# Post-norms of a two-block transformer kernel: GpSimd adds three of the eight branch tiles to x

## The chip, the cores and the metric

The kernel runs on one core of one Trainium2 chip. A core has five engines that run side by side, each in its own order: TensorE (PE in the profile) for matrix products, VectorE (DVE), ScalarE (ACT), GpSimd (POOL), and SyncE (SP), which issues the DMAs. They wait for each other through semaphores. The metric is the time of one execution on the device in microseconds; the median of three timed runs stands for the kernel.

## What is computed

The reference chains two transformer blocks over x of 512 positions by 1024 channels. The first block has two layers; the second has four sub-layers (a state-space and differential-attention mixer, an MLP, a retention and window-attention mixer, another MLP), each wrapped in the same way. The part that matters here is that wrapping and the MLP inside it:

```python
def rms_norm_2(x, w=None):
    x32 = x.astype(jnp.float32)
    y = x32 * lax.rsqrt(jnp.mean(x32 * x32, axis=-1, keepdims=True) + EPS)
    if w is not None:
        y = y * w.astype(jnp.float32)
    return y.astype(x.dtype)

def sandwich(x, c_act, sublayer, g_pre, g_post, w_mod, b_mod):
    shift, scale, gate = jnp.split(c_act @ w_mod + b_mod, 3, axis=-1)
    h = rms_norm_2(x, g_pre) * (1 + scale[:, None]) + shift[:, None]
    return x + gate[:, None] * rms_norm_2(sublayer(h), g_post)

def squared_relu_mlp(h, w1, w2):
    return jnp.square(jax.nn.relu(h @ w1)) @ w2
```

The sum `x + gate * norm(branch)` in the last line of `sandwich` is what the kernel calls the post-norm; the norm ahead of the sub-layer is the pre-norm. There are four of each.

## The kernel before

Activations lie with channels on the 128 partitions and the 512 positions along a row, so x is eight tiles of 128x512 (`X[:, j, :]`, `x_t` in the profile), one for each 128 channels. The sub-layer's output is in eight tiles `Y[:, j, :]` (`tiles` in the profile).

A matrix product in float32 is made of three passes over numbers split into a high and a low part. A weight tile is fetched raw into `w_raw` (a ring of four, `issue_fetch`, line 185), and GpSimd splits it piece by piece, 128x512 at a time, into `w_high` by a copy (line 207) and `w_low` by a subtraction (line 209). The pieces lie in a ring of four (`HRING`), so the split of piece n waits until TensorE has used piece n-4 (`unit_done`). GpSimd does nothing else in the second block; its queue is the sequence of these splits. `unit` (line 213) takes one weight tile through TensorE in lines 228, 231 and 234. `unit_pair` (line 242) takes two weight tiles at once, one x tile after the other (lines 265 to 267), and is used right after a norm, where the x tiles come one by one; its two weight tiles are four pieces, the whole ring.

A post-norm (`post_norm`, line 1192) goes like this. `scale_out` (line 780) turns the sums of squares of Y into the reciprocal root and spreads it over all partitions in the bank `outs` in PSUM: VectorE line 786, ScalarE line 790, VectorE line 793, TensorE line 310. Then VectorE does two operations for each of the eight tiles: it scales Y by the gain and by `outs` (line 1201, SCALAR_TENSOR_TENSOR, one input in SBUF and one in PSUM), and adds it to x (line 1204, TENSOR_TENSOR, both inputs in SBUF), with a wait between them, since the second reads what the first wrote. After each tile `then` is called. In the first three post-norms that is `square_part` (line 662): ScalarE squares the new x tile (line 670), and TensorE adds its column sums to a bank (line 310, four matrix products), one tile later in TensorE's order. In the last post-norm it is `store` (line 3043): TensorE transposes the tile by four products (line 3052), ScalarE copies it out of PSUM (line 3056), and SyncE writes it to memory (line 3061).

After the first three post-norms comes a pre-norm (line 1163): `scale_out` again, now on the sums of squares of x, then for each tile VectorE line 1177, ScalarE line 1182, VectorE line 1188. Then `unit_pair` starts on the first tile. The order of everything is the order in which the code is written; each engine walks through the same program and keeps its own instructions. In this order the splits of the next pair are called inside `unit_pair`, behind the post-norm and the pre-norm, neither of which has an instruction on GpSimd.

## Time and profile before

| what | value |
|---|---|
| median of 3 runs | 3709.35 us (3705.66 to 3712.0) |
| the profiled execution, its own time | 3711.7 us |
| its span in the trace | 3709.9 us |
| TensorE busy | 3533.9 us, 95% of the span |
| GpSimd busy | 2072.9 us, 56% |
| VectorE busy | 1633.8 us, 44% |
| ScalarE busy | 1018.8 us, 27% |
| chain that ended last, by engine | PE 87%, DVE 7%, ACT 4% |
| post-norm scaling, line 1201 | 32 instructions, 0.74 us each |
| post-norm addition, line 1204 | 32 instructions, 0.69 us each |
| GpSimd's subtraction, line 209 | 1067 instructions, 1.29 us at the median |

The span runs from the first to the last instruction; the execution's own time is 1.8 us longer. In the timeline a row gives the start in us, the duration in us, the engine, the line, and the output and the inputs; what stands in brackets is how long the engine had been idle and what released it. The four post-norms lie at 2575, 2954, 3315 and 3694 us.

### The profile page before, as it was taken

What the parts mean: (1) busy time and instruction counts of PE and PEld (TensorE: products, weight loads), DVE (VectorE), ACT (ScalarE), POOL (GpSimd) and SP (SyncE); (2) the same over time, 40 slices, a digit from 0 to 9 for tenths busy, and PEclk for the clock granted to TensorE, in tenths of its full rate; (3) what the DMA queues carried; (4) which work ended last, traced back from release to release, by engine and by line L of the source; (5) the groups of instructions that cost most, each with busy time, mean ns of one, the idle gap of its engine ahead of it and who ended that gap; (6) DMA issues with size and microseconds to landing.
All of it is one profiled execution on the core that took longest, in us unless ns stands there. A gap on an engine that the chain in (4) does not pass through costs nothing.

```text
span 3709.9 us, 45174 instructions
## 1 busy us (share of the span) xinstructions
PE 3533.9 (95%) x17597; PEld 2768.1 (75%) x17597; DVE 1633.8 (44%) x2485; ACT 1018.8 (27%) x1967; POOL 2072.9 (56%) x2138
## 2 busy tenths in 40 slices
PE   8999998999999999999998999997999899989998
PEld 6777777888777777778886767775888677668886
DVE  3564436755436553476554444234322233233222
ACT  2344224212223341432112454333111133211111
POOL 5444574767554446557764554442666544447664
PEclk9999999999999999999998999998999999989999
DMA  4222233665221214246642222211333222123332
GB/s 139 63 63 63 85 90 95 193 186 161 84 74 56 68 43 118 70 128 185 184 134 70 64 70 63 77 56 53 107 97 91 85 74 57 57 64 91 97 91 74
DMA packets 578940, 345.22 MB, mean 93 GB/s; under 512 B 16047, under 2 KB 562216, under 8 KB 578728
## 3 DMA queue, kind: packets, MB, share of 16 engines
q1 hardware_dynamic: 577432, 340.17, 31.5%
q8 instruction: 141, 2.31, 0.3%
q10 hardware_dynamic: 1296, 2.16, 0.2%
q14 instruction: 71, 0.58, 0.0%
HBM read 340.14 MB, written 2.14 MB: 92 GB/s over the span
## 4 chain that ended last, share of the span: by engine, by line
PE 87%; DVE 7%; ACT 4%; issue 2%; DMA 1%; SPq 1%; POOL 0%; DVEq 0%; ACTq 0%
PE gemm L228 23%; PE gemm L231 23%; PE gemm L234 23%; PE scores L310 6%; PE outs L310 6%; PE scores L1557 1%; PE gemm L265 1%; PE gemm L266 1%; PE gemm L267 1%; DVE x_t L1204 0%; DVE tiles L1201 0%; DVE tiles L1650 0%; ACT tiles L670 0%; PE scores L2354 0%; DMA w_raw<-in_w_in 0%
## 5 line engine op out<-in xcount | busy, mean ns | idle before, releaser
L207 POOL CAST w_high<-w_raw 128x512 fp32r<-128x512 f32 (+1 forms) x1067 | 696.2, 652 | 1521.5 <-PE gemm L234 1163.9
L209 POOL TENSOR_TENSOR w_low<-w_raw,w_high 128x512 fp32r<-128x512 f32 (+1 forms) x1067 | 1388.7, 1302 | 85.4
L228 PE MATMUL gemm<-x_high,w_high 128*128 128x512 f32 x2584 | 716.5, 399 | 24.8 <-ACT tiles L1256 5.0
L231 PE MATMUL gemm<-x_low,w_high 128*128 128x512 f32 x2584 | 695.0, 391 | 0.0
L234 PE MATMUL gemm<-x_high,w_low 128*128 128x512 f32 x2584 | 693.3, 390 | 0.0
L228 PEld LDWEIGHTS gemm<-x_high,w_high 128*128 128x128 f32 x2584 | 475.2, 189 | 133.1 <-issue 21.2
L231 PEld LDWEIGHTS gemm<-x_low,w_high 128*128 128x128 f32 x2584 | 486.3, 188 | 104.9
L234 PEld LDWEIGHTS gemm<-x_high,w_low 128*128 128x128 f32 x2584 | 486.1, 188 | 103.3
L228 PE MATMUL gemm<-split_tiles,w_high 128*128 128x512 f32 (+1 forms) x1456 | 392.0, 390 | 9.6 <-DVE tiles L1647 2.6
L231 PE MATMUL gemm<-split_tiles,w_high 128*128 128x512 f32 (+1 forms) x1456 | 380.5, 382 | 0.0
L234 PE MATMUL gemm<-split_tiles,w_low 128*128 128x512 f32 (+1 forms) x1456 | 378.9, 381 | 0.0
L228 PEld LDWEIGHTS gemm<-split_tiles,w_high 128*128 128x128 f32 x1456 | 263.3, 189 | 71.5 <-issue 7.9
L231 PEld LDWEIGHTS gemm<-split_tiles,w_high 128*128 128x128 f32 x1456 | 268.2, 189 | 53.5
L234 PEld LDWEIGHTS gemm<-split_tiles,w_low 128*128 128x128 f32 x1456 | 267.8, 189 | 52.6
L1866 ACT ACTIVATE work<-gemm 128x512 f32<-128x512 f32 x64 | 38.3, 598 | 480.1 <-PE gemm L234 469.4
L514 ACT ACTIVATE work<-gemm,layer_params 128x512 f32<-128x512 f32 x88 | 68.4, 779 | 288.5 <-PE gemm L234 283.3
L1874 DVE SCALAR_TENSOR_TENSOR work<-gemm,work 128x512 f32<-128x512 f32 x64 | 44.3, 693 | 233.8 <-ACT work L1866 233.8
L310 PE MATMUL scores<-tiles 64*128 64x512 f32 (+6 forms) x564 | 131.2, 498 | 0.7 <-DVE split_tiles L2778 0.7
L1908 DVE TENSOR_TENSOR tiles<-tiles,gemm 128x512 f32<-128x512 f32 x48 | 33.0, 688 | 223.4 <-PE gemm L234 223.3
L310 PEld LDWEIGHTS outs<-work,tiles 128*64 128x64 f32 (+1 forms) x1312 | 96.6, 151 | 46.0 <-issue 33.0
L310 PE MATMUL outs<-work,tiles 128*64 128x128 f32 (+4 forms) x1312 | 124.9, 292 | 2.0 <-ACT work L2361 1.3
L310 PE MATMUL outs<-tiles,mats 128*32 128x128 f32 (+1 forms) x968 | 84.4, 341 | 40.4 <-ACT tiles L670 27.3
(351 smaller groups left out, 3647.5 us busy)
## 6 DMA issues: line engine op xcount, KB each, us to landing
w_raw<-in_mlp_w SPq DMA_DIRECT2D x112, 512.0 KB, 4.0
w_raw<-in_mod_w SPq DMA_DIRECT2D x96, 512.0 KB, 3.8
w_raw<-in_w_in SPq DMA_DIRECT2D x88, 512.0 KB, 3.8
w_raw<-in_f_w_up SPq DMA_DIRECT2D x88, 512.0 KB, 5.0
w_raw<-in_e_w_in SPq DMA_DIRECT2D x48, 512.0 KB, 3.9
w_raw<-in_f_w_down SPq DMA_DIRECT2D x32, 512.0 KB, 4.1
w_raw<-in_o_w_in SPq DMA_DIRECT2D x30, 512.0 KB, 3.9
w_raw<-in_w_branch SPq DMA_DIRECT2D x48, 256.0 KB, 2.6
```

What stands on the lines that cost most here:

```text
L207: me.pool.tensor_copy(WH[:, h, 0:n], W32[:, s, c0:c0 + n]).then_inc(sem["w_rounded"], 1)
L209: me.pool.tensor_tensor(WL[:, h, 0:n], W32[:, s, c0:c0 + n], WH[:, h, 0:n].bitcast(F32), ALU.subtract).then_inc(sem["w_split"], 1)
L228: me.pe.matmul(o, WH[:, h, (k - k0) * cols:(k - k0 + 1) * cols], src(k)[0], start=begin and k == 0, stop=False)
L231: me.pe.matmul(o, WH[:, h, (k - k0) * cols:(k - k0 + 1) * cols], src(k)[1], start=False, stop=False)
L234: mm = me.pe.matmul(o, WL[:, h, (k - k0) * cols:(k - k0 + 1) * cols], src(k)[0], start=False, stop=end and k == K - 1)
L265: me.pe.matmul(G[:, bank, :], wh, hi, start=k == 0, stop=False)
L266: me.pe.matmul(G[:, bank, :], wh, lo, start=False, stop=False)
L267: last = me.pe.matmul(G[:, bank, :], wl, hi, start=False, stop=k == K - 1)
L310: return me.eng.matmul(o, l, r, start=start, stop=stop)
L514: me.act.activation(acc, o, ACT.Identity, bias=c["f_conv_b"][:, tile:tile + 1], scale=kc[1]).then_inc(sem["act_step"], 1)
L1866: me.act.activation(r, G[:, b, :], ACT.Relu).then_inc(sem["act_step"], 1)
L1874: me.dve.scalar_tensor_tensor(h, G[:, b, :], 0.0, r, ALU.max, ALU.mult).then_inc(sem["dve_step"], 1)
```

## The change

Four things are done. `post_norm` takes the next pair's weight tiles as an argument and splits them first, by the new `prepare_pair`, so that these splits stand in GpSimd's queue ahead of the additions below; `unit_pair` then uses the pieces that lie ready, or calls `prepare_pair` itself where nothing was prepared. The eight tiles are taken two at a time: two scalings, then the addition of the first. The addition of the second of each two is GpSimd's for tiles 1, 3 and 5, which waits for VectorE's addition of the tile ahead; for tile 7 it stays with VectorE. And what follows a tile waits for the engine that added it. The last post-norm prepares no pair. Five small functions give each pair's weight tiles a name.

```diff
+        def prepare_pair(me, weights, K):
+
+            raw = [fetch(me, w, K * P, P) for w in weights]
+            step = HWIDE // P
+            me.prepared = []
+            for k0 in range(0, K, step):
+                piece = []
+                for s, landed in raw:
+                    h, rounded, split, done = split_piece(me, s, landed, k0 * P, step * P)
+                    me.raw_free[s] = ("w_split", split)
+                    piece.append((h, split, done))
+                me.prepared.append(piece)
+
         def unit_pair(me, weights, K, src, ready):
 
-            raw = [fetch(me, w, K * P, P) for w in weights]
+            if me.prepared is None:
+                prepare_pair(me, weights, K)
+            pieces, me.prepared = me.prepared, None
...
             if me.act:
-                me.act.wait_ge(sem["dve_step"], ready)
+                me.act.wait_ge(sem[ready[0]], ready[1])
...
-        def post_norm(me, s_, then):
+        def post_norm(me, s_, then, following=None):
 
             gain = MD[:, 24 * s_ + 16:24 * s_ + 24]
+            if following is not None:
+                prepare_pair(me, following, KD)
             spread = scale_out(me, me.squares_read[KD - 1], 1.0, 1e-6)
             if me.dve:
                 me.dve.wait_ge(sem["pe_step"], spread)
-            for j in range(KD):
-                scaled, added = me.tick("dve_step"), me.tick("dve_step")
+            scaled, added = {}, {}
+
+            def gained(j):
+
+                scaled[j] = me.tick("dve_step")
                 if me.dve:
                     me.dve.scalar_tensor_tensor(Y[:, j, :], Y[:, j, :], gain[:, j:j + 1], O[:, 0, :], ALU.mult,
                                                 ALU.mult).then_inc(sem["dve_step"], 1)
-                    me.dve.wait_ge(sem["dve_step"], scaled)
+
+            def added_by_vector(j):
+
+                added[j] = ("dve_step", me.tick("dve_step"))
+                if me.dve:
+                    me.dve.wait_ge(sem["dve_step"], scaled[j])
                     me.dve.tensor_tensor(X[:, j, :], X[:, j, :], Y[:, j, :], ALU.add).then_inc(sem["dve_step"], 1)
-                then(j, added)
+
+            def added_by_pool(j):
+
+                added[j] = ("pool_step", me.tick("pool_step"))
+                if me.pool:
+                    me.pool.wait_ge(sem["dve_step"], added[j - 1][1])
+                    me.pool.tensor_tensor(X[:, j, :], X[:, j, :], Y[:, j, :], ALU.add).then_inc(sem["pool_step"], 1)
+
+            for j in range(0, KD, 2):
+                gained(j)
+                gained(j + 1)
+                added_by_vector(j)
+                (added_by_pool if j < KD - 2 else added_by_vector)(j + 1)
+                then(j, added[j])
+                then(j + 1, added[j + 1])
...
-            post_norm(me, 0, then)
+            post_norm(me, 0, then, mlp_pair(0))
...
                 if me.pe:
-                    me.pe.wait_ge(sem["dve_step"], added)
+                    me.pe.wait_ge(sem[added[0]], added[1])
```

VectorE's order in the first post-norm, before, from the end of `scale_out` on; line 1201 scales a tile and line 1204 adds it to x (the pattern of two goes on to the eighth tile):

```order
L793 RECIPROCAL scales<-scales 128x128 [waits act_step]
L1201 SCALAR_TENSOR_TENSOR tiles<-tiles,modulations,outs 128x512 [waits pe_step]
L1204 TENSOR_TENSOR x_t<-x_t,tiles 128x512 [waits dve_step]
L1201 SCALAR_TENSOR_TENSOR tiles<-tiles,modulations,outs 128x512
L1204 TENSOR_TENSOR x_t<-x_t,tiles 128x512 [waits dve_step]
L1201 SCALAR_TENSOR_TENSOR tiles<-tiles,modulations,outs 128x512
L1204 TENSOR_TENSOR x_t<-x_t,tiles 128x512 [waits dve_step]
```

And with the change, the whole post-norm, where the two lines are 1233 and 1241:

```order
L804 RECIPROCAL scales<-scales 128x128 [waits act_step]
L1233 SCALAR_TENSOR_TENSOR tiles<-tiles,modulations,outs 128x512 [waits pe_step]
L1233 SCALAR_TENSOR_TENSOR tiles<-tiles,modulations,outs 128x512
L1241 TENSOR_TENSOR x_t<-x_t,tiles 128x512 [waits dve_step]
L1233 SCALAR_TENSOR_TENSOR tiles<-tiles,modulations,outs 128x512 x2
L1241 TENSOR_TENSOR x_t<-x_t,tiles 128x512 [waits dve_step]
L1233 SCALAR_TENSOR_TENSOR tiles<-tiles,modulations,outs 128x512 x2
L1241 TENSOR_TENSOR x_t<-x_t,tiles 128x512 [waits dve_step]
L1233 SCALAR_TENSOR_TENSOR tiles<-tiles,modulations,outs 128x512 x2
L1241 TENSOR_TENSOR x_t<-x_t,tiles 128x512 [waits dve_step] x2
L797 TENSOR_SCALAR scales<-outs 128x128 [waits pe_step]
```

The 16 instructions are 13, no addition follows straight behind the scaling that it reads, and three additions are gone.

GpSimd's order at the same place, before: the last three pieces of the pair that follows the first post-norm, and then the first pieces of the unit behind that pair:

```order
L207 CAST w_high<-w_raw 128x512 [waits unit_done,w_landed0]
L209 TENSOR_TENSOR w_low<-w_raw,w_high 128x512 [waits w_rounded]
L207 CAST w_high<-w_raw 128x512 [waits unit_done]
L209 TENSOR_TENSOR w_low<-w_raw,w_high 128x512 [waits w_rounded]
L207 CAST w_high<-w_raw 128x512 [waits unit_done]
L209 TENSOR_TENSOR w_low<-w_raw,w_high 128x512 [waits w_rounded]
L207 CAST w_high<-w_raw 128x512 [waits unit_done,w_landed1]
L209 TENSOR_TENSOR w_low<-w_raw,w_high 128x512 [waits w_rounded]
L207 CAST w_high<-w_raw 128x512 [waits unit_done]
L209 TENSOR_TENSOR w_low<-w_raw,w_high 128x512 [waits w_rounded]
```

With the change, where line 1248 is the addition to x:

```order
L207 CAST w_high<-w_raw 128x512 [waits unit_done,w_landed0]
L209 TENSOR_TENSOR w_low<-w_raw,w_high 128x512 [waits w_rounded]
L207 CAST w_high<-w_raw 128x512 [waits unit_done]
L209 TENSOR_TENSOR w_low<-w_raw,w_high 128x512 [waits w_rounded]
L207 CAST w_high<-w_raw 128x512 [waits unit_done]
L209 TENSOR_TENSOR w_low<-w_raw,w_high 128x512 [waits w_rounded]
L1248 TENSOR_TENSOR x_t<-x_t,tiles 128x512 [waits dve_step] x3
L207 CAST w_high<-w_raw 128x512 [waits unit_done,w_landed1]
L209 TENSOR_TENSOR w_low<-w_raw,w_high 128x512 [waits w_rounded]
L207 CAST w_high<-w_raw 128x512 [waits unit_done]
L209 TENSOR_TENSOR w_low<-w_raw,w_high 128x512 [waits w_rounded]
```

The pair's splits stand where they stood, and three additions are put between them and the next unit's splits, each with a wait for VectorE.

ScalarE's squares of x in the first post-norm, before and with the change (line 670 is 681 there):

```order
L790 ACTIVATE scales<-scales 128x128 [waits dve_step]
L670 ACTIVATE tiles<-x_t 128x512 [waits dve_step] x4
L670 ACTIVATE tiles<-x_t 128x512 [waits pe_step,dve_step] x4
L790 ACTIVATE scales<-scales 128x128 [waits dve_step]
```

```order
L801 ACTIVATE scales<-scales 128x128 [waits dve_step]
L681 ACTIVATE tiles<-x_t 128x512 [waits dve_step]
L681 ACTIVATE tiles<-x_t 128x512 [waits pool_step]
L681 ACTIVATE tiles<-x_t 128x512 [waits dve_step]
L681 ACTIVATE tiles<-x_t 128x512 [waits pool_step]
L681 ACTIVATE tiles<-x_t 128x512 [waits pe_step,dve_step]
L681 ACTIVATE tiles<-x_t 128x512 [waits pe_step,pool_step]
L681 ACTIVATE tiles<-x_t 128x512 [waits pe_step,dve_step] x2
L801 ACTIVATE scales<-scales 128x128 [waits dve_step]
```

The order of the squares is the same; the second, fourth and sixth now wait for GpSimd. SyncE's order has no difference at all, and TensorE's only the semaphore of three waits, in the last post-norm's transposes.

## Rows read from the trace of the kernel before

**Rows 1.** the page, chain by engine; the chain by line, 3690 to 3710 us

```profile
PE 87%; DVE 7%; ACT 4%; issue 2%; DMA 1%; SPq 1%; POOL 0%; DVEq 0%; ACTq 0%
...
by line: DVE x_t L1204 27.7%; DVE tiles L1201 27.2%; PE outs L310 8.2%; PE scores L3052 5.6%; DVE scales L793 4.8%; DVE tiles L1908 3.5%; ACT tiles L670 3.2%; ACT tiles L3056 3.0%; issue 2.3%; ACT scales L790 1.6%; DVE scales L786 1.5%
```

**Rows 2.** timeline, first post-norm: start, duration, engine, line, operands [idle <-releaser]

```profile
2575.03 0.75 DVE L1201 SCALAR_TENSOR_TENSOR tiles<-tiles,modulations,outs 128x512 f32<-128x512 f32 x1 [1.25 <-PE outs L310]
2575.81 0.69 DVE L1204 TENSOR_TENSOR x_t<-x_t,tiles 128x512 f32<-128x512 f32 x1
2576.42 0.74 DVE L1201 SCALAR_TENSOR_TENSOR tiles<-tiles,modulations,outs 128x512 f32<-128x512 f32 x1
2576.54 0.63 ACT L670 ACTIVATE tiles<-x_t 128x512 f32<-128x512 f32 x1 [3.75 <-DVE x_t L1204]
```

**Rows 3.** timeline, end of that post-norm and start of the pre-norm behind it

```profile
2586.22 0.63 ACT L670 ACTIVATE tiles<-x_t 128x512 f32<-128x512 f32 x1 [0.75 <-PE outs L310]
...
2587.62 0.29 DVE L786 TENSOR_SCALAR scales<-outs 128x128 f32<-128x128 f32 x1 [1.44 <-PE outs L310]
...
2591.41 1.41 DVE L1177 SCALAR_TENSOR_TENSOR work<-x_t,modulations,outs 128x512 f32<-128x512 f32 x2 [2.17 <-PE outs L310]
2592.20 1.38 ACT L1182 ACTIVATE x_high<-work,modulations 128x512 fp32r<-128x512 f32 x2 [3.94 <-DVE work L1177]
```

**Rows 4.** line 1204, all and last eight: ns min/median/max, first and last start

```profile
L1204 DVE TENSOR_TENSOR x_t<-x_t,tiles x32: 691/692/693, 2575.8 to 3704.7; 128x512 f32<-128x512 f32 x32
...
L1204 DVE TENSOR_TENSOR x_t<-x_t,tiles x8: 691/692/693, 3695.0 to 3704.7; 128x512 f32<-128x512 f32 x8
```

**Rows 5.** GpSimd: first instruction after the first post-norm; line 209 throughout

```profile
2601.37 0.73 POOL L207 CAST w_high<-w_raw 128x512 fp32r<-128x512 f32 x1 [29.13 <-PE gemm L267]
...
L209 POOL TENSOR_TENSOR w_low<-w_raw,w_high x1067: 452/1287/2414, 11.7 to 3678.8; 128x512 fp32r<-128x512 f32 x171, 128x256 fp32r<-128x256 f32 x5, 128x128 fp32r<-128x128 f32 x2
```

**Rows 6.** timeline, VectorE and GpSimd at once, both with two SBUF inputs

```profile
439.30 0.69 DVE L1650 TENSOR_TENSOR tiles<-tiles 128x512 f32<-128x512 f32 x1
439.36 1.78 POOL L209 TENSOR_TENSOR w_low<-w_raw,w_high 128x512 fp32r<-128x512 f32 x1
...
440.75 0.94 DVE L1814 TENSOR_TENSOR x_low<-tiles,x_high 128x512 fp32r<-128x512 f32 x1 [0.76 <-ACT x_high L1811]
```

**Rows 7.** timeline, VectorE reading PSUM while GpSimd subtracts

```profile
2544.78 1.26 POOL L209 TENSOR_TENSOR w_low<-w_raw,w_high 128x512 fp32r<-128x512 f32 x1
2544.88 0.75 DVE L2440 SCALAR_TENSOR_TENSOR tiles<-tiles,second_params,scores 128x512 f32<-128x512 f32 x1 [1.51 <-PE scores L310]
```

**Rows 8.** timeline, start of the kernel: copies behind transposes; GpSimd releases TensorE

```profile
7.50 0.69 DVE L3119 COPY x_t<-scores 128x512 f32<-128x512 f32 x1 [6.63 <-PE scores L3114]
...
8.35 0.69 DVE L3119 COPY x_t<-scores 128x512 f32<-128x512 f32 x1 [0.16 <-PE scores L3114]
...
14.35 1.77 POOL L209 TENSOR_TENSOR w_low<-w_raw,w_high 128x512 fp32r<-128x512 f32 x1
...
16.18 0.50 PE L265 MATMUL gemm<-x_high,w_high 128*128 128x512 f32 x1 [1.06 <-POOL w_low L209]
```

**Rows 9.** timeline, end of last post-norm; its stores, us to landing last

```profile
3705.44 1.11 PE L3052 MATMUL scores<-mats,x_t 128*128 128x128 f32 x4 [0.27 <-DVE x_t L1204]
3706.59 0.60 ACT L3056 ACTIVATE tiles<-scores 128x512 f32<-128x512 f32 x1 [0.79 <-PE scores L3052]
...
out<-tiles SPq DMA_DIRECT2D x8, 256.0 KB, 2.3
```

**Rows 10.** TensorE timeline: first product of a pair, and where products shorten, twice

```profile
2593.85 0.77 PE L265 MATMUL gemm<-x_high,w_high 128*128 128x512 f32 x1 [2.48 <-DVE x_low L1188]
...
2598.68 0.51 PE L267 MATMUL gemm<-x_high,w_low 128*128 128x512 f32 x1
...
3333.50 0.77 PE L265 MATMUL gemm<-x_high,w_high 128*128 128x512 f32 x1 [2.47 <-DVE x_low L1188]
...
3339.61 0.40 PE L267 MATMUL gemm<-x_high,w_low 128*128 128x512 f32 x1
```

More of the change, by code:

```diff
@@ L555, in up @@
                     if q == 0:
-                        first_two = unit_pair(me, [wcols(a["f_w_up"], l, 0, KD, half * D_FF) for half in range(2)], KD,
+                        first_two = unit_pair(me, up_pair(l), KD,
                                               xs, me.x_ready)
@@ L1161, in modulation, with even_pair, odd_pair, mlp_pair @@
             me.modulated = post
+        def even_pair():
+            return [a["e_w_in_2"][0][:, c0:c0 + P].rearrange("(k p) n -> p k n", p=P) for c0 in (D + 8 * P, D + 12 * P)]
+        def odd_pair():
+            return [a["o_w_in_2"][0][:, c0:c0 + P].rearrange("(k p) n -> p k n", p=P)
+                    for c0 in (3 * D + 4 * P, 3 * D + 5 * P)]
+        def mlp_pair(layer):
+            return [a["mlp_w1_2"][layer][:, q * P:(q + 1) * P].rearrange("(k p) n -> p k n", p=P) for q in range(2)]
+        def mixer_pair(l):
+            return [wcols(a["w_in"], l, 0, KD, n * P) for n in (16, 17)]
+        def up_pair(l):
+            return [wcols(a["f_w_up"], l, 0, KD, half * D_FF) for half in range(2)]
         def pre_norm(me, s_):
@@ L1884, in up @@
                     if q == 0:
[L1885 to L1886 removed]
+                        first_two = unit_pair(me, mlp_pair(layer), KD, xs, me.x_ready)
                     done = first_two[q] if q < 2 else unit(me, w, KD, xs, q % 2)
```

38 lines of the change are left out of this document (16 added, 22 removed).

## The prediction

> **What bounds the kernel now.** The first view to read is the chain of work that ended last. Over the whole span it is TensorE's for 87% and VectorE's for 7% [rows 1], so an edit on VectorE or GpSimd counts only where TensorE waits for it. The second view is therefore the same chain over the last 20 us: there lines 1204 and 1201 carry 27.7% and 27.2% of it [rows 1]. A post-norm is a place of that kind. The third view is the timeline of the first one. The scaling of tile 0 starts at 2575.03 and its addition at 2575.81, 0.78 later, because it waits for the scaling's result; the next scaling starts 0.61 after the addition [rows 2]. That is 1.39 us for a tile, and the eight additions of the last post-norm start over 9.7 us, 1.39 each, every one of them 0.69 long [rows 4]. ScalarE's square takes 0.63 and had been idle 0.75 before the last one [rows 2, 3], so VectorE sets the pace. Counted from the first scaling, the last addition ends at 0.78 + 7 x 1.385 + 0.69 = 11.15 us, the last square starts at 11.19, and at 12.59 `scale_out` goes on [rows 2, 3]. GpSimd meanwhile does nothing: its next instruction starts at 2601.37 after 29.13 us of idle time, so it had been done since 2572.24, 2.8 us before the first scaling [rows 5].
>
> **VectorE's part.** Three of 16 instructions go, and the order changes, so that no addition stands right behind the scaling that it reads. Two scalings that don't depend on each other start 0.67 apart (the pair of line 1177 takes 1.41 for two instructions whose likes take 0.74) [rows 2, 3]. Two tiles then take 0.67 + 0.67 + 0.61 = 1.95 us in place of 2.77. The first addition starts at 1.34 and ends at 2.03; after three such groups (5.85) the addition of tile 6 starts at 7.19, that of tile 7 at 7.80, and it ends at 8.49. VectorE alone would be 2.66 us earlier. About 0.6 of that for each group is the addition that is gone, the rest is the wait that now lies behind other work.
>
> **GpSimd's part.** The trace has no GpSimd addition in place with plain float32 output. The nearest row is its subtraction of two SBUF tiles of the same size, 1.29 at the median [rows 5] and 1.26 in a quiet place [rows 7]; I take 1.28. The hand-over from VectorE's addition to ScalarE is 0.04 (end 2576.50, start 2576.54) [rows 2], and GpSimd to TensorE 0.06 (end 16.12, start 16.18) [rows 8]; VectorE to GpSimd isn't shown, so I take 0.08, between 0.04 and 0.15. The addition of tile 1 then runs from 2.11 to 3.39, that of tile 5 from 6.01 to 7.29.
>
> Here is the place where it can go wrong: both engines read two tiles from SBUF. In [rows 6] VectorE's addition begins at 439.30 and ends at 439.99; GpSimd's subtraction, begun at 439.36, takes 1.78 in place of 1.28, so it ends 1.15 after VectorE's. Then VectorE's subtraction, begun at 440.75 while GpSimd is busy, takes 0.94 and ends 0.55 after GpSimd's end (441.14). They take turns, with an overlap of 0.13. But with one input in PSUM, as line 1201 has, VectorE isn't held: line 2440 starts 0.10 into a GpSimd subtraction and takes its 0.75, and the subtraction takes 1.26 [rows 7]. So the scalings of tiles 2 and 3 go on beside GpSimd, and only the addition of tile 2 must end no sooner than 3.39 + 0.55 = 3.94. By itself it ends at 1.95 + 2.03 = 3.98. It fits, by 0.04 us; each 0.1 us by which GpSimd is later than I take it costs VectorE 0.06 to 0.1, three times in a post-norm.
>
> The Trainium skill ("Perfetto Trace Analysis", Optimizing Scalar/DVE Operations) speaks against the change: since GpSimd and VectorE share an SBUF read port, moving work from one to the other might not help. Its page "SBUF — State Buffer" (Who interferes with whom) is narrower: a VectorE instruction with two SBUF inputs and a reading GpSimd instruction shut each other out for the whole instruction, one with a single SBUF input doesn't take part. By that rule to the letter the addition of tile 2 starts at 3.39 and ends at 4.08, 0.10 late each time, and the sum below would be 0.3 x 4 = 1.2 us smaller. The rows with the overlap of 0.13 decide for me.
>
> **What comes after a tile.** The squares stay in order. That of tile 5 starts at 7.33 and ends at 7.96, that of tile 6 at 8.00 to 8.63, that of tile 7 between 8.53 (addition's end plus 0.04) and 8.67 (ScalarE free), against 11.19. The gain is 2.52 to 2.66, and I take 2.6. ScalarE, idle half the time before, is nearly full at the end, which is what is late next. Everything from there to the pair's first product keeps its length. Three post-norms: 3 x 2.6 = **7.8 us**.
>
> In the last post-norm the follower is four transposes, 1.11 us when alone [rows 9], and now tiles come in twos. How closely such groups follow each other isn't shown there; at the kernel's start the copies behind two groups of four begin 0.85 apart [rows 8]. With 0.85, tiles 1 to 7 start at 3.45, 4.30, 5.40, 6.25, 7.35, 8.20 and 9.05; before, tile 7 started at 11.22 (3705.44 less 3694.22, 0.78 ahead of the first addition) [rows 4, 9]. That is 2.17. With 1.11 tile 7 starts at 10.1 and the gain is 1.1. The copy (0.60) keeps up with either, and the stores land 2.3 after issue [rows 9]; as they now come closer together the last may lose 0.1 or so. I take **2.0 us**, between 1.1 and 2.2.
>
> **The splits put first.** They cost nothing: no GpSimd instruction stands between the old place and the new, so the splits run when they ran, and SyncE's fetches stand in the same order. They have a purpose: behind the additions, they would have waited for VectorE. What is queued behind the three additions is the next unit's split, which waits for the pair's first products and started at 2601.37; GpSimd is done with x at about 2582.3. Also, the additions stand behind the pair's last split, which waits for the sub-layer's last product; it ended 2.8 us before the first scaling and 4.8 before the addition is wanted [rows 5].
>
> **Sum.** 7.8 + 2.0 = 9.8 us. Against the profiled execution (span 3709.9, own time 3711.7) that gives 3701.9; the median of the runs is 2.35 lower, 3709.35, and gives **3699.6**.
>
> **Rivals.** (a) GpSimd's addition takes longer than a subtraction, or starts later. With 1.78 us, as in the held rows, two tiles take 0.08 + 1.78 + 0.55 = 2.41, the last addition ends at 2.03 + 7.23 + 0.61 = 9.87, and a post-norm gains 1.28: 5.1 in all, 3704.2. For it: such additions aren't in the trace, the output type differs, and the maximum of line 209 is 2.41. Against it: its median is 1.29 over 1067 instructions [rows 5]. At 2.2 us nothing would be gained.
>
> (b) The ends of the small terms fall badly. TensorE runs products at half its speed after each norm: 0.63 us long until 2598.68, 4.8 after the pair's first product, and 6.1 after it in the third place, then 0.40 [rows 10]. That is the step from 1.2 to 2.4 GHz. The pairs now start 2.6, 5.2 and 7.8 us earlier, and the rise may come 1.3 us later or sooner after each start; at half speed 1.3 us costs 0.65. All three late, and transposes at 1.11: 7.8 + 1.1 - 2.0 = 6.9, 3702.5. The good ends give 3697.
>
> (c) Slower: GpSimd and VectorE shut each other out in the scalings too, in spite of [rows 7], because the scaling's output goes to the tile's place in SBUF. Then the scaling of tile 2 (1.95) holds GpSimd until 2.56, its addition ends at 3.84, the scaling of tile 3 waits until 3.71 and the addition of tile 2 starts at 4.38. Two tiles take 3.04 us in place of 2.77, the last addition ends at 11.76, and four post-norms lose 2.4: 3711.8. It decides as soon as two tiles take over 2.84 us. Against it are [rows 7], where VectorE's output is in SBUF as well.
>
> **How the numbers follow.** Forecast as worked out, 3697.5 to 3702.5 with the clock's and the runs' own scatter: 0.72. (a) 0.12, (b) 0.12, (c) 0.04. The range holds the forecast, (b) and about half of (a): 3697.0 to 3704.3. What a measurement of this kernel can tell from no change is about 0.2%, 7.4 us, so faster means below 3701.9. Nine tenths of the forecast lie there and some of (b): 0.70. Slower by that much needs more than (c) gives: 0.03. The rest, 0.27, is within it.
>
> **What would show it.** In the changed kernel, line 1233 in twos 0.67 apart; the additions of line 1241 that follow GpSimd's at 0.69 to 0.72; line 1248 twelve times at 1.28, starting 0.04 to 0.15 after VectorE's addition; the last square 8.5 to 8.7 after the first scaling; the last transposes at 9.1. A scaling over 0.75 speaks for (c), line 1248 over 1.4 for (a), and transposes 1.1 apart mean the smaller second term. If all that holds and the time doesn't fall by 8 to 11 us, the cause is downstream: the step of the clock after each pair's first product is the place to look.

## The result and the profile after

The changed kernel takes 3695.8 us at the median of eight runs (3688.74 to 3698.41), the kernel of before in the same session 3706.88 (eight runs, 3703.86 to 3712.0). That is 11.1 us less; the ratio is 0.9967 with a 95% interval of 0.9958 to 0.9976. The forecast was 3699.6 with a range down to 3697.0. Faster was right, 9.8 us was near, and the time is 1.2 us under the range.

The timeline of the first post-norm after the change, which answers to [rows 2] (columns as there; "x2" merges two instructions that follow each other):

```profile
2564.00 1.40 DVE L1233 SCALAR_TENSOR_TENSOR tiles<-tiles,modulations,outs 128x512 f32<-128x512 f32 x2 [1.25 <-PE outs L321]
...
2565.32 0.68 DVE L1241 TENSOR_TENSOR x_t<-x_t,tiles 128x512 f32<-128x512 f32 x1
2565.92 1.40 DVE L1233 SCALAR_TENSOR_TENSOR tiles<-tiles,modulations,outs 128x512 f32<-128x512 f32 x2
...
2566.08 1.28 POOL L1248 TENSOR_TENSOR x_t<-x_t,tiles 128x512 f32<-128x512 f32 x1 [4.87 <-DVE x_t L1241]
...
2567.24 0.68 DVE L1241 TENSOR_TENSOR x_t<-x_t,tiles 128x512 f32<-128x512 f32 x1
...
2567.39 1.19 ACT L681 ACTIVATE tiles<-x_t 128x512 f32<-128x512 f32 x2 [0.73 <-POOL x_t L1248]
...
2568.00 1.28 POOL L1248 TENSOR_TENSOR x_t<-x_t,tiles 128x512 f32<-128x512 f32 x1 [0.64 <-DVE x_t L1241]
```

Two scalings of line 1233 take 1.40 together, 0.66 apart. The addition of tile 0 starts at 1.32 after the first scaling and lasts 0.68, GpSimd's addition starts 0.08 after its end and lasts 1.28, and the addition of tile 2 starts 1.92 after that of tile 0. My working had 1.95, 0.08, 1.28. GpSimd's addition ends at 2567.36, 0.12 after VectorE's next one has started, and that one still takes 0.68: it isn't held. By the 0.55 of [rows 6] it had to end no sooner than 2567.91, and it ended at 2567.92: it fits by 0.01, where the working had 0.04. The Trainium skill ("SBUF — State Buffer", Who interferes with whom) calls the port pair that the two share an exclusive lock. Taken to the letter, as the prediction did, with the lock held for the whole instruction, VectorE's addition would start at 2567.36; the rows differ from that by an overlap of 0.12, where [rows 6] had 0.13.

The end of the same stretch, which answers to [rows 3]:

```profile
2571.07 1.29 DVE L1241 TENSOR_TENSOR x_t<-x_t,tiles 128x512 f32<-128x512 f32 x2
2571.24 1.79 ACT L681 ACTIVATE tiles<-x_t 128x512 f32<-128x512 f32 x3 [0.73 <-POOL x_t L1248]
...
2573.80 0.29 DVE L797 TENSOR_SCALAR scales<-outs 128x128 f32<-128x128 f32 x1 [1.44 <-PE outs L321]
...
2577.59 1.41 DVE L1204 SCALAR_TENSOR_TENSOR work<-x_t,modulations,outs 128x512 f32<-128x512 f32 x2 [2.17 <-PE outs L321]
...
2580.03 0.77 PE L276 MATMUL gemm<-x_high,w_high 128*128 128x512 f32 x1 [2.47 <-DVE x_low L1215]
...
2584.39 0.40 PE L277 MATMUL gemm<-x_low,w_high 128*128 128x512 f32 x1
```

`scale_out` goes on at 2573.80, 9.80 after the first scaling, against 12.59. The last two additions end at 2572.36, 8.36 after the first scaling. Three squares of 0.63 lie in 1.79, so they start 0.58 apart, and the last of them starts at 2572.40, 0.04 behind the last addition. I had let them take 0.63 plus a hand-over. The pair's first product comes at 16.03, against 18.82, which is 2.79 less. The second and third post-norm give the same to 0.01. VectorE's additions over the whole span, with ns minimum, median and maximum, and a row of who waited for them (us, times):

```profile
L1241 DVE TENSOR_TENSOR x_t<-x_t,tiles x20: 678/683/689, 2565.3 to 3681.3; 128x512 f32<-128x512 f32 x20
...
  ACT tiles L681: 14.1, 3
```

The same view for GpSimd's additions:

```profile
L1248 POOL TENSOR_TENSOR x_t<-x_t,tiles x12: 1268/1277/1286, 2566.1 to 3679.6; 128x512 f32<-128x512 f32 x12
...
  ACT tiles L681: 5.8, 8
```

Twenty additions are VectorE's and twelve GpSimd's, each of these 1.27 to 1.29. ScalarE waited eight times for GpSimd's, 0.73 each: it is the follower, and still has room. The last post-norm, which answers to [rows 9]:

```profile
3677.07 3.49 PE L3102 MATMUL scores<-mats,x_t 128*128 128x128 f32 x16 [0.23 <-POOL x_t L1248]
3677.50 6.51 SPq L3111 DMA_DIRECT2D out<-tiles  x8
...
3680.93 1.81 PE L3102 MATMUL scores<-mats,x_t 128*128 128x128 f32 x12 [0.37 <-POOL x_t L1248]
3681.62 1.75 ACT L3106 ACTIVATE tiles<-scores 128x512 f32<-128x512 f32 x3 [0.39 <-PE scores L3102]
```

Sixteen transposes (four tiles) follow each other for 3.49 us from 3677.07, 0.87 for each tile; the last twelve (three tiles) take 1.81, 0.60 for each. From the first scaling (3673.66) to the end of the span it is 13.54 us, against 15.68: 2.14 less.

Behind that number two things changed that pull in opposite directions. The busy times of its stretches show them, first two of the changed kernel and then one of before (behind POOL stand the granted clock of TensorE, the DMA share and GB/s):

```profile
3673.66:3680.50 6.84, 4.54 (x20) 3.62 (x20) 6.84 (x11) 2.14 (x4) 3.45 (x3) 0.54 0.23 67
3680.50:3683.40 2.90, 1.88 (x13) 1.26 (x12) 1.53 (x3) 2.48 (x5) 0.37 (x1) 1.00 0.98 278
```

```profile
3702.00:3707.00 5.00, 3.74 (x14) 2.14 (x12) 3.31 (x5) 2.20 (x4) 0.00 (x0) 0.50 0.61 179
```

In the changed kernel TensorE's clock is back at 1.00 for the last three tiles; in before it is 0.50 there. So the last copy out of PSUM ends 9.71 us after the first scaling (3681.62 + 1.75) and not 12.97 (3706.59 + 0.60), 3.26 earlier. But the eight stores now come so close together that the DMA engines are busy for 98%, and from the last copy's end to the end of the span it is 3.8 us against 2.7. About 1.1 of the 3.26 are lost there.

The four places add up to 3 x 2.79 + 2.14 = 10.5 us. From the first scaling of the first post-norm to the end of the span the two traces differ by 11.7 (1134.87 and 1123.20). The remaining 1.2 and the 11 us by which this trace is ahead at the first scaling already (2564.0 against 2575.0), before the first changed instruction, were what the experiments had to explain.

### The profile page after: what moved, and what is told of

Same layout as the page of the kernel before. It is cut to its first block, busy times and chain, and to the rows that moved or that the text cites. A ratio compares the mean times of both kernels' runs of the same rounds, so it can differ in the third digit from the quotient of the medians.

```text
span 3687.2 us, 45174 instructions
## 1 busy us (share of the span) xinstructions
PE 3521.7 (96%) x17597; PEld 2759.6 (75%) x17597; DVE 1623.9 (44%) x2473; ACT 1018.1 (28%) x1967; POOL 2094.5 (57%) x2150
## 3 DMA queue, kind: packets, MB, share of 16 engines
q10 hardware_dynamic: 1296, 2.16, 0.2%
HBM read 340.14 MB, written 2.14 MB: 93 GB/s over the span
## 4 chain that ended last, share of the span: by engine, by line
PE 87%; DVE 7%; ACT 3%; issue 1%; DMA 1%; POOL 0%; SPq 0%; POOLq 0%; DVEq 0%; ACTq 0%
PE gemm L228 24%; PE gemm L231 23%; PE gemm L234 23%; PE scores L321 6%; PE outs L321 6%; PE scores L1608 1%; PE gemm L276 1%; PE gemm L277 1%; PE gemm L278 1%; DMA w_raw<-in_w_in 1%; DVE tiles L1233 0%; DVE tiles L1701 0%; PE scores L2404 0%; DVE work L1597 0%; DVE tiles L1698 0%
```

## Experiments

In the table, "first product" is the time from the first scaling of a post-norm to the first product of the pair behind it (the same in all three places to 0.02), "shorter after" the time from there to the first product of 0.40 us, in the first, second and third place, "last" the time from the first scaling of the last post-norm to the end, and "from first scaling" the whole stretch from the first scaling of the first post-norm to the end of the span. All are from one profile each.

| kernel | first scaling at | first product | shorter after | last | from first scaling |
|---|---|---|---|---|---|
| before | 2575.03 | 18.82 | 5.2, 5.1, 6.1 | 15.68 | 1134.9 |
| before_again | 2568.93 | 18.82 | 5.1, 4.8, 6.1 | 15.71 | 1134.8 |
| before_third | 2572.73 | 18.82 | 5.2, 5.1, 6.4 | 15.67 | 1135.0 |
| after | 2564.00 | 16.03 | 4.4, 3.6, 4.8 | 13.54 | 1123.2 |
| after_again | 2568.15 | 16.03 | 3.9, 3.0, 5.5 | 13.50 | 1122.2 |
| after_third | 2567.95 | 16.03 | 4.4, 3.5, 4.8 | 13.54 | 1123.3 |
| order_only | 2573.10 | 17.84 | 6.1, 3.1, 3.8 | 14.58 | 1129.0 |
| splits_behind | 2575.51 | 16.44 | 4.3, 3.0, 5.1 | 13.53 | 1123.3 |
| old_order_pool | 2570.41 | 18.18 | 5.6, 6.0, 3.9 | 15.03 | 1132.4 |
| pool_twice | 2567.45 | 19.56 | 3.9, 3.0, 5.2 | 17.25 | 1136.5 |
| padded | 2571.56 | 16.03 | 5.2, 5.6, 3.4 | 13.60 | 1129.0 |
| before_busy | 2567.20 | 17.69 | 0.3, 0.3, 0.3 | 15.66 | 1124.2 |
| kept_busy | 2562.85 | 14.89 | 0.3, 0.3, 0.3 | 13.55 | 1115.4 |
| kept_busy_again | 2567.63 | 14.88 | 0.3, 0.3, 0.3 | 13.50 | 1115.2 |

### The same two kernels again

Nothing is edited in these four runs.

> The kernel of before once more, nothing changed. Theory SCATTER (TensorE's clock rises at a moment that varies from execution to execution): the first product of 0.40 us comes anywhere from 3.5 to 6.1 us after each pair's first product, as low as in the changed kernel's trace (4.4, 3.6, 4.8) in at least one of the three places. Theory DENSER (the shorter post-norm itself makes the rise come sooner): 5.1 to 6.1 us in all three places, as in the first trace. Both: first scaling to the pair's first product 18.8 us in the first three norms, first scaling of the last post-norm to the end of the span 15.7, and a ratio to before within 0.9985 to 1.0015.

> The changed kernel once more. From its first trace: first scaling to the pair's first product 16.03 us three times (2.79 less than before), first scaling of the last post-norm to the end 13.5 (2.2 less). Local sum 3 x 2.79 + 2.2 = 10.6. Theory SCATTER: the time is 10 to 11 us under before, ratio about 0.9971, and the rise of the clock comes 3.5 to 6 us after the pair's first product. Theory DENSER: 12 us or more under before, ratio 0.9967 or less, and the rise comes within 5 us in all three places again.

before_again took 3707.3 us (ratio 1.0001, 0.9992 to 1.0010), after_again 3695.61 against 3705.49 (ratio 0.9971, 0.9960 to 0.9982). The local times came out as expected to 0.03 us. On the rise of the clock neither theory had it whole. SCATTER wanted one of before's three places as low as 3.5 to 4.8, and the second came at 4.8, the edge of that; DENSER wanted all three at 5.1 to 6.1. But the three numbers of before came back within 0.3, and those of after within 0.7, which is nearer to DENSER. In after_again the ratio was SCATTER's 0.9971, and the third rise, 5.5, is over DENSER's 5.

> The kernel of before, a third profile, for two things that its first two traces left open. The moment of the first scaling of the first post-norm, up to which every kernel here runs the same instructions, was 2562.9 to 2575.5 us in ten profiles: theory SCATTER AHEAD says it lands anywhere in that stretch again. And the first short product came 5.2, 5.1, 6.1 and 5.1, 4.8, 6.1 after the pair's first: theory KERNEL'S OWN says the same three within 0.4 again. From the first scaling to the end of the span: 1134.8 within 0.5.

> The changed kernel, a third profile. SCATTER AHEAD: first scaling of the first post-norm anywhere from 2563 to 2576. KERNEL'S OWN: first short product within 0.6 of 4.1, 3.3 and 5.2 after the pair's first, in sum 2.5 us or more under before's 16.2. From the first scaling to the end 1122 to 1123.5, so 11.5 to 12.7 under before, of which 3 x 2.79 + 2.2 = 10.6 are in the post-norms and the rest is the clock's. If the sum of the three comes out at 16 again, the clock's part is luck.

before_third repeated its three numbers again (5.2, 5.1, 6.4), after_third too (4.4, 3.5, 4.8). They are the kernel's own: their sum is 16.0 to 16.8 us in three profiles of before and 12.4 to 12.7 in three of after. The stretch from the first scaling to the end was 1134.8 to 1135.0 and 1122.2 to 1123.3, so the change is worth 11.7 in the first and the third pair of traces and 12.6 in the second. after_third's ratio was 0.9957 (0.9942 to 0.9972, four runs against seven). And SCATTER AHEAD held: the first scaling came at 2572.7 and 2568.0. Over the fourteen profiles of the table it lies between 2562.9 and 2575.5. In padded the four added multiplications of VectorE, 2.6 us, are ahead of it, and in the three kernels with "busy" in their names (below) TensorE's first fillers; in splits_behind four splits are not ahead of it any more. In the other nine each engine has the same instructions ahead of it, and it lies between 2564.0 and 2575.0, 11 us apart. That is scatter of the executions, as large as the change's worth. Much of it goes with the granted clock: of the 57 executions of before on record that this and the later experiments were measured against, the twelve with a mean granted clock of 0.975 took 3710.4 us on average and the ten with 0.978 took 3703.5. Why the clock differs from one execution to the next is not shown.

### What the order alone is worth

```diff
-                (added_by_pool if j < KD - 2 else added_by_vector)(j + 1)
+                added_by_vector(j + 1)
```

> All eight additions are VectorE's, in the changed order (two scalings, then their two additions), and the next pair's splits stand first as in the change. GpSimd adds nothing. Theory ORDER (a good part is the wait between scaling and addition, which the order hides): pitches 0.66 + 0.66 + 0.60 + 0.60 = 2.52 us for two tiles against 2.77, the last addition ends at 10.2 after the first scaling against 11.15, so 1.0 us less in each post-norm and 4.0 in all, ratio 0.9989. Theory ENGINE (only the additions that GpSimd takes count): 0 to 0.3 us in each, within 1 us of before. What GpSimd's three additions are worth by themselves is then the difference to the changed kernel, 1.8 us in each post-norm by ORDER.

The time was 3702.36 against 3705.49, ratio 0.9990 (0.9981 to 0.9999). The timeline of VectorE in its first post-norm:

```profile
2573.10 1.41 DVE L1233 SCALAR_TENSOR_TENSOR tiles<-tiles,modulations,outs 128x512 f32<-128x512 f32 x2 [1.25 <-PE outs L321]
2574.43 1.29 DVE L1241 TENSOR_TENSOR x_t<-x_t,tiles 128x512 f32<-128x512 f32 x2
2575.63 1.40 DVE L1233 SCALAR_TENSOR_TENSOR tiles<-tiles,modulations,outs 128x512 f32<-128x512 f32 x2
```

Two tiles take 2.53 us (2573.10 to 2575.63), and the first product comes at 17.84, 0.98 under before; the last stretch is 1.1 shorter. ORDER holds. Of the 2.79 us in a place, 0.98 are the wait between scaling and addition, and 1.81 are GpSimd's. From the first scaling to the end of the span this one profile is 5.9 us shorter, more than the 4.0 of the four places; its products also shorten sooner in two of the three (3.1 and 3.8).

### The splits put first

```diff
-            post_norm(me, 0, then, mlp_pair(0))
+            post_norm(me, 0, then)
```

(and the same for the two others.)

> The changed kernel without its other half: the next pair's weights are split where they were before, in GpSimd's order behind the additions to x. My working had this as the purpose of the early splits. Theory NEEDED: the splits, four pieces of 1.9 us, come late and the pair's first product waits for them, 1 us or more in each of three places, 3 us in all over the changed kernel. Theory HIDDEN: GpSimd's last addition ends 7.2 us after the first scaling, the pieces are ready at 9.1, 11.0, 12.9 and 14.8, and the first product comes at 16.0, so nothing waits: within 0.5 us of the changed kernel, and first scaling to first product 16.0 as with it.

The time was 3697.54, ratio 0.9979 (0.9970 to 0.9987), and the first product came at 16.44 in place of 16.03. Neither theory had that. The pieces are ready in time, as HIDDEN said (the last split ends at 2591.1, 15.6 us after the first scaling), but their work gets in VectorE's way:

```profile
2581.43 1.28 POOL L1248 TENSOR_TENSOR x_t<-x_t,tiles 128x512 f32<-128x512 f32 x1 [0.64 <-DVE x_t L1241]
...
2582.59 1.70 DVE L1241 TENSOR_TENSOR x_t<-x_t,tiles 128x512 f32<-128x512 f32 x2
2582.65 1.09 POOL L207 CAST w_high<-w_raw 128x512 fp32r<-128x512 f32 x1
...
2583.82 1.60 POOL L209 TENSOR_TENSOR w_low<-w_raw,w_high 128x512 fp32r<-128x512 f32 x1
...
2584.32 0.63 ACT L681 ACTIVATE tiles<-x_t 128x512 f32<-128x512 f32 x1 [0.38 <-DVE x_t L1241]
```

GpSimd's last addition ends at 2582.71 and its first split, a copy with one SBUF input, is next, while VectorE adds tiles 6 and 7. The copy takes 1.09 in place of 0.61 and the two additions 1.70 in place of 1.29: they take turns. The last square comes 8.81 after the first scaling and not 8.40. So the splits put first are worth 0.41 us a place, 1.2 in all, by keeping GpSimd still during the last two additions, and not by being ready sooner. The 1.2 is the sum of the places; the stretch from the first scaling to the end, 1123.3, is within what the three profiles of the changed kernel gave.

### Do the two engines hold each other?

Old order, GpSimd waiting only for its own tile:

```diff
-                    me.pool.wait_ge(sem["dve_step"], added[j - 1][1])
+                    me.pool.wait_ge(sem["dve_step"], scaled[j])
...
                 gained(j)
-                gained(j + 1)
                 added_by_vector(j)
+                gained(j + 1)
```

> GpSimd adds tiles 1, 3 and 5 as in the change, but in the old order: scaling j, its addition, scaling j+1, and GpSimd's addition waits only for the scaling of its own tile, so that VectorE's next scaling and addition run beside it. Theory TURNS (a VectorE instruction with two SBUF inputs and a GpSimd one wait for each other): VectorE's addition of tiles 2, 4 and 6 is held, takes about 1.2 us in place of 0.68 and ends 0.55 after GpSimd's; two tiles take 2.57 us, the last addition ends at 10.5 after the first scaling, the pair's first product comes at 18.2, 0.6 under before, and four post-norms give 2.4 us. Theory FREE (they don't hold each other, the order in pairs is all in the waits): two tiles take 2.04 us, the last addition ends at about 9.0, the first product comes at 16.6 and the gain is 8.8 us.

3704.88 against 3708.13, ratio 0.9991 (0.9982 to 1.0001). The first product came at 18.18, as TURNS had it to 0.02:

```profile
2572.62 1.27 POOL L1248 TENSOR_TENSOR x_t<-x_t,tiles 128x512 f32<-128x512 f32 x1 [5.02 <-DVE tiles L1233]
2573.23 1.20 DVE L1241 TENSOR_TENSOR x_t<-x_t,tiles 128x512 f32<-128x512 f32 x1
...
2575.17 1.27 POOL L1248 TENSOR_TENSOR x_t<-x_t,tiles 128x512 f32<-128x512 f32 x1 [1.28 <-DVE tiles L1233]
2575.78 1.20 DVE L1241 TENSOR_TENSOR x_t<-x_t,tiles 128x512 f32<-128x512 f32 x1
```

VectorE's addition begins 0.61 into GpSimd's, takes 1.20 in place of 0.68 and ends 0.54 after GpSimd's end (2573.89 and 2574.43). The same three additions on GpSimd, without the order that keeps them apart from VectorE's, give 0.64 us a place in place of 2.79. FREE, which wanted 16.6, falls. The interval of the whole time includes no change; it is the local times that decide.

Twice the work on GpSimd:

```diff
                     me.pool.wait_ge(sem["dve_step"], added[j - 1][1])
+                    me.pool.tensor_tensor(T2[:, j, :], X[:, j, :], Y[:, j, :], ALU.add)
```

> The changed kernel, with each of GpSimd's three additions done twice: once into a scratch tile that nobody reads, once into x. It asks how much room is left behind GpSimd. Theory TURNS with the 0.55 measured before: GpSimd's two additions end 0.08 + 2 x 1.28 = 2.64 after VectorE's addition, the next one of VectorE ends at 3.1 to 3.2 (if it doesn't slip in between the two: then sooner, 2.0, and GpSimd's second is held by 0.5 instead), against 1.92 now. With 3.2 the first product comes at 16.0 + 3.8 = 19.8, over before's 18.8; if it slips in between, GpSimd's second addition ends 0.5 later and the last square decides: first product at 17.5 to 18.5. Theory ROOM (GpSimd has a lot of slack): under 17.

One run, 3705.67; the first product came at 19.56.

```profile
2569.53 1.27 POOL L1248 TENSOR_TENSOR work<-x_t,tiles 128x512 f32<-128x512 f32 x1 [5.02 <-DVE x_t L1241]
2570.69 0.69 DVE L1241 TENSOR_TENSOR x_t<-x_t,tiles 128x512 f32<-128x512 f32 x1
2570.76 1.73 POOL L1249 TENSOR_TENSOR x_t<-x_t,tiles 128x512 f32<-128x512 f32 x1
...
2572.46 1.27 POOL L1248 TENSOR_TENSOR work<-x_t,tiles 128x512 f32<-128x512 f32 x1
...
2572.60 1.67 DVE L1241 TENSOR_TENSOR x_t<-x_t,tiles 128x512 f32<-128x512 f32 x1
```

VectorE's addition of tile 2 did slip in between the two (2570.69), and GpSimd's second was held to 1.73. I had priced that at 17.5 to 18.5. I missed what comes next: GpSimd is late from then on, and VectorE's addition of tile 4 meets it in full (1.67 at 2572.60). ROOM is out: with three more additions of 1.28 in a place the pair's first product comes 3.5 us later. How much less work would have fitted isn't shown.

### What sets when the clock rises

```diff
+            for j in range(4 if following is not None else 0):
+                me.tick("dve_step")
+                if me.dve:
+                    me.dve.tensor_tensor(T2[:, j, :], Y[:, j, :], O[:, 0, :], ALU.mult).then_inc(sem["dve_step"], 1)
```

> The changed kernel with four VectorE products of 0.66 us into a scratch tile ahead of the first scaling in the first three post-norms, so that the pair's first product comes 18.7 us after the old place of the first scaling, as late as in the kernel of before, but with the squares as dense as in the change. It asks what sets when TensorE's clock rises. Theory LENGTH (the rise goes by when the pair starts, not by how dense the squares are): the first short product comes 5.1, 5.0 and 6.1 us after the pair's first, as in both traces of before, and the time is 2.2 to 3 us under before. Theory DENSER: 4.4, 3.6, 4.8 as in the changed kernel, and 3.5 to 5 us under before. Theory SCATTER: neither, some other three numbers between 3 and 6.

3703.18 against 3708.13, ratio 0.9988 (0.9979 to 0.9997). The three numbers were 5.2, 5.6 and 3.4: not those of before, though the pair starts as late, and not those of the change, though the squares are as dense. LENGTH and DENSER both fall. The whole time, 4.95 us under before, is in DENSER's stretch of 3.5 to 5, but a median of this scatter doesn't decide it against the three numbers. SCATTER as an accident from run to run had fallen with the repeats of before and after. What is left is that these two kernels have three numbers of their own that come back, and that the others, profiled once each, have others, between 3.0 and 6.1; what makes them isn't shown.

### The clock kept up

```diff
+        def busy(me, n):
+
+            if me.pe and me.prepared:
+                h, split, done = me.prepared[0][0]
+                me.pe.wait_ge(sem["w_split"], split)
+                for _ in range(n):
+                    me.pe.matmul(Q[:, 0, :], WH[:, h, 0:P], WH[:, h, :], start=True, stop=True)
...
                     last.then_inc(sem["pe_step"], 1)
+                    if i in after:
+                        busy(me, 4)
...
             if me.pe:
+                busy(me, 7)
                 me.pe.wait_ge(sem["dve_step"], rec)
                 for q in range(4):
                     last = mm(me, O[:, 0, q * P:(q + 1) * P], M[f"row{q}"], s_)
                 last.then_inc(sem["pe_step"], 1)
+                busy(me, 9)
```

(`after` is tiles 0, 2 and 4; the last two pieces are in `square_part` and `scale_out`. `busy` does nothing where no pair is prepared. It comes to 44 fillers in each of the three places, the first of them ahead of the first scaling.)

> The changed kernel, and in the first three post-norms and the pre-norms behind them TensorE fills its idle time with products into a bank that nobody reads: 4 after the squares of tiles 0, 2 and 4, 7 ahead of each spread of the scales and 9 behind it, 43 in each of three places. Theory CLOCK (the half speed after a norm is what the idle time costs): the granted clock stays at 1.00 from the first scaling to the pair, the spread ahead of the pre-norm takes 1.16 us in place of 2.08, the pair's first product comes at about 14.9 after the first scaling in place of 16.0, and its products are 0.40 us from the start, which saves half of 4.3 us. 3.2 us a place, 10 us in all: about 3686, ratio 0.994 or less. Theory IN THE WAY (the fillers stand ahead of products that the chain needs, and the clock falls all the same): 0 to 3 us over the changed kernel.

3684.4 against 3708.13, ratio 0.9937 (0.9924 to 0.9949). The busy times of the stretch from the first scaling to the pair's first product and of the 4 us behind it (x is the count; behind POOL the granted clock, 1.00 being 2.4 GHz and 0.50 being 1.2, then DMA):

```profile
core 0: us, PE busy (x) PEld busy (x) DVE busy (x) ACT busy (x) POOL busy (x), PEclk, DMA share, GB/s
2562.85:2577.74 14.89, 13.59 (x109) 8.36 (x108) 11.91 (x19) 6.51 (x11) 3.85 (x3) 1.00 0.04 13
2577.74:2582.00 4.26, 4.26 (x19) 3.52 (x20) 4.26 (x7) 2.18 (x3) 0.00 (x0) 1.00 0.00 0
```

Three rows of its timeline:

```profile
2574.11 1.16 PE L321 MATMUL outs<-scales,mats 128*128 128x128 f32 x8
...
2577.74 0.47 PE L276 MATMUL gemm<-x_high,w_high 128*128 128x512 f32 x1 [0.40 <-DVE x_low L1227]
...
2578.05 0.40 PE L277 MATMUL gemm<-x_low,w_high 128*128 128x512 f32 x1
```

In the changed kernel the same places read 0.50 up to the pair and 0.51 in its first 4.4 us:

```profile
2564.00:2570.00 6.00, 1.87 (x25) 0.61 (x25) 6.00 (x10) 2.51 (x5) 2.63 (x3) 0.50 0.10 29
2570.00:2576.00 6.00, 3.55 (x42) 1.53 (x43) 3.61 (x6) 2.61 (x5) 1.21 (x1) 0.50 0.01 3
...
2580.00:2584.40 4.40, 4.37 (x11) 3.47 (x12) 4.40 (x7) 2.17 (x3) 0.00 (x0) 0.51 0.00 0
2584.40:2588.00 3.60, 3.60 (x17) 3.00 (x16) 3.47 (x7) 2.17 (x3) 0.81 (x1) 1.00 0.00 0
```

CLOCK holds in kind: the spread takes 1.16 in place of 2.08, the first product comes at 14.89 and its followers are 0.40 long. 1.14 us a place are from the first, the rest from the pair. The size was less than the 10 us expected: from the first scaling to the end it is 1115.4 against 1123.2, 7.8 less. The session's 23.7 us under before can't be set against the 11.1 of another session.

### The change with the clock kept up in both

before_busy is kept_busy with the additions in the old order, all on VectorE, and fillers behind the squares of tiles 0 to 5:

```diff
                 gained(j)
-                gained(j + 1)
                 added_by_vector(j)
-                (added_by_pool if j < KD - 2 else added_by_vector)(j + 1)
+                gained(j + 1)
+                added_by_vector(j + 1)
```

> The order of before (scaling, addition, all sixteen VectorE's) with TensorE's idle time filled as in kept_busy. With the clock up in both, what the change to the additions is worth stands without the clock. Theory PLACE: first scaling to the pair's first product 14.9 + 2.8 = 17.7 in three places, last post-norm 15.7, first scaling to the end of the span 1115.35 + 10.5 = 1125.9, and the time is 10.5 over kept_busy. Theory CLOCK PART: the change is worth 12 us or more here too, 1127.4 or more, so something besides the post-norms pays.

> The filled version of the changed kernel again, on the same chip as the one above. From its first trace: 14.89 us from first scaling to the pair's first product, granted clock 1.00 throughout, 1115.35 from the first scaling to the end, and about 3684 to 3686, ratio 0.993 to 0.995. Both theories of the run above take this as their base; if it isn't reproduced within 0.6 us from the first scaling to the end, neither can be told from it.

before_busy took 3693.75 (ratio 0.9960, 0.9945 to 0.9975), kept_busy_again 3684.26 (0.9936, 0.9919 to 0.9953): 9.5 us apart. From the first scaling to the end it is 1124.2 and 1115.2, 9.0 apart, and not 10.5. The stretches from one post-norm to the next show where: 375.64 and 372.84, 356.37 and 355.11, 376.53 and 373.72, and 15.66 and 13.50 at the end. Three of the four give 2.80, 2.81 and 2.16, as PLACE has it; the second gives only 1.26. There the filled version falls to half speed once, 228 us behind the post-norm, and before_busy doesn't:

```profile
3163.00:3168.00 5.00, 2.74 (x13) 1.37 (x15) 1.98 (x3) 0.00 (x0) 2.78 (x3) 1.00 0.05 13
3168.00:3173.00 5.00, 5.00 (x29) 3.86 (x26) 1.24 (x2) 0.31 (x1) 0.00 (x0) 0.66 0.13 39
3173.00:3178.00 5.00, 3.53 (x15) 2.23 (x13) 1.29 (x2) 0.00 (x0) 3.77 (x4) 1.00 0.00 0
```

A clock of 0.66 over 5 us is a loss of 1.7 us, and GpSimd's splits in the two traces step by 1.6 against each other just there: they start 5.25 apart ahead of it (3161.93 and 3167.18) and 3.66 behind it (3173.17 and 3176.83). With the 1.5 that the second place is short of, the sum is 10.5. So the four places are worth 10.5 us by their own intervals. That nothing else pays but the clock follows from adding this stay at half speed back; no run without it was made.

## Why the prediction was right and where it was wrong

**What bounds a post-norm**: right. VectorE set the pace, and each place became shorter by what VectorE and the follower lost. **VectorE's part**: right in kind, a little small: the pitches were 0.66 and 0.60 where I had 0.67 and 0.61, a group took 1.92 and not 1.95, and the last addition ended at 8.36 and not 8.49. VectorE alone is 2.79 earlier, not 2.66. **GpSimd's part**: right in every number. The 1.28 and the fit with VectorE's next addition were worked out from rows; the 0.08 was a pick between 0.04 and 0.15, and with 0.15 the fit would have been lost. **The squares**: I left open 2.52 to 2.66 and took 2.6, with ScalarE at 0.63 and a hand-over for each. It was 2.79 in each place, above my upper end: 0.13 of the 0.19 is VectorE's, and 0.06 is ScalarE's, which keeps up because its squares overlap (0.58 apart); that two of its instructions take less than twice 0.72 stood in [rows 3] (1.38). Together that term was mis-sized by 3 x 0.19 = 0.6 us. **The last post-norm**: 2.14 where I took 2.0, but that is luck. The pitch of 0.85 from [rows 8] held for the first tiles (0.87); then the clock rose, which the working had nothing for, and the last copy came 3.26 us earlier where the working had 2.17. Against that I let the stores lose 0.1 by coming closer together, and they lost 1.1. Two terms missed by about 1 us each and cancelled. **The splits put first**: the sum was right, but not the reason. I wrote that behind the additions they would have waited for VectorE, as if that would cost; they would have been ready in time, and the 0.41 us comes from the additions of VectorE that they would have held. The Trainium skill's warning ("Perfetto Trace Analysis", Optimizing Scalar/DVE Operations), that such a move might not help, is nearly borne out by old_order_pool: with the same three additions moved and VectorE's own beside them, 0.64 of 2.79 is left. In the changed kernel's order it doesn't apply.

**The clock**: the sum had nothing for it, and rival (b) treated it as something that could fall either way. It fell on the good side in all three places and did so again in each repeat, 12.4 to 12.7 us at half speed against 16.0 to 16.8. What is left of 11.7 to 12.6 after 10.5, between 1.2 and 2.1 us, I put down to it; half of the 3.7 to 4.1 us less at half speed would be 1.8 to 2.1. The working gave no reason for putting it at nothing, and none for the way it would fall. That the two kernels differ in it could not be read from the trace of before, and padded shows that it goes neither by the start of the pair nor by the squares.

**The sum's starting level, and with it the range**, is the step that failed. I wrote that the good ends give 3697, and made that the lower end. It comes out as 3709.35 less 2.66 for each of three post-norms, 2.2 for the last and 0.65 for each of three rises of the clock, 12.1 us in all. The measured change was 11.1 by the medians, and 11.7, 12.6 and 11.7 from the first scaling on, so these ends were wide enough but for one pair of traces, though that of the squares was 0.13 us a place too low. What lay outside was the level: 3709.35 is the median of three runs, where eight gave 3706.88 and the later sessions 3705.49, 3708.13 and 3707.8. Of the miss of 3.8 us, 2.5 are the level of before and 1.3 the change (11.1 for 9.8): the squares at 2.6 for 2.79, the last post-norm at 2.0 for 2.14, and the clock at nothing. I named "the runs' own scatter" and gave it no width, with a spread of 6.3 us in three runs on the table. The profiled execution was itself late: at its first scaling, 2575.03, it was the second latest of the fourteen.

**The rivals**: (a) fell at once, since the addition takes what the subtraction takes. (c) fell with scalings of 0.74 beside GpSimd.

## What to carry to other kernels

An addition moved from VectorE to GpSimd helped here as far as it lay beside VectorE instructions with at most one SBUF input: the order (two scalings that read PSUM, then the addition that doesn't) was worth 2.15 of 2.79 us at each place, with the same instructions on the same engines. About 0.98 of that the order gives with VectorE alone (order_only). Where a norm leaves TensorE idle, its half speed afterwards costs too, here three quarters of what moving the additions gave: filling the idle time with products that nobody reads gave another 7.8 us from the first scaling on, and 7.7 between medians of one session (3691.96 for after_third, 3684.26 for kept_busy_again), and is the best version here. And a range for a change of a few parts in a thousand has to hold the scatter of the level it starts from: single runs of before lay up to 13.9 us apart in one session, and the medians of its sessions 2.6.

## What the runs showed beyond what was expected

GpSimd's copy, with a single SBUF input, holds VectorE's two-input addition as its subtraction does (1.09 for 0.61, and 0.41 for VectorE, in splits_behind). VectorE's held addition ends 0.54 to 0.56 after GpSimd's end in every case seen. The same instructions up to the first post-norm took from 2564.0 to 2575.0 us, and the whole time goes with the granted clock of the execution. With the eight stores closer together the DMA engines were busy for 98% near the end, and about 1.1 us of the last post-norm's gain was lost behind the last copy. And the length of TensorE's stay at half speed behind a norm differs by up to 3.4 us from place to place and kernel to kernel, comes back within 0.3 us in three profiles of before and within 0.7 in three of after, and what sets it stays open.
